# The halo row's output projection behind the first tile's, and three residual loads during the attention

## The edit

The halo row's matmuls stand behind those of tile 0, in banks 6 and 7 instead of 0 and 1; the waits for the end of the attention go to tile 0, the wait for `xh` goes to the step `n2c` 0. The residual loads have a step of their own: those of tiles 0 to 2 come at head step 112 of the 136 of the attention, the others one by one behind the projections.

```diff
         if n == 84:
             out += [("load", 0)]
+        if n == 112:
+            out += [("xrload", 0), ("xrload", 1), ("xrload", 2)]
     out += pv_steps(NQ * 8 - 1) + [("yfin", NQ - 1)]
     assert not mods
-    out += [("oh",), ("n2a", 0)]
     for t in range(NOWN):
-        out += [("op", t), ("n2a", t + 1)]
+        out += [("op", t)] + ([("oh",), ("n2a", 0)] if t == 0 else []) + ([("xrload", t + 3)] if t + 3 < NOWN else []) + [("n2a", t + 1)]
...
                 elif kind == "oh":
-                    q.wait_ge(v_yT, NQ)
-                    q.wait_ge(a_yc, 4 * NCB)
-                    q.wait_ge(v_ws, 32)
                     q.wait_ge(v_A2, 1)
-                    q.wait_ge(a_ex, NQ * 8)
                     for half in range(2):
                         for kc in range(8):
-                            mm = T.matmul(PS[half][0:1, :], yT[:, kc, 2048:2049], wout[:, kc, half * 512:(half + 1) * 512],
+                            mm = T.matmul(PS[6 + half][0:1, :], yT[:, kc, 2048:2049], wout[:, kc, half * 512:(half + 1) * 512],
...
                     if t == 0:
-                        q.wait_ge(v_xh, 2)
+                        q.wait_ge(v_yT, NQ)
+                        q.wait_ge(a_yc, 4 * NCB)
+                        q.wait_ge(v_ws, 32)
+                        q.wait_ge(a_ex, NQ * 8)
...
                     if i == 0:
+                        q.wait_ge(v_xh, 2)
...
-                        V.tensor_tensor(xh[0:1, half * 512:(half + 1) * 512], PS[half][0:1, :],
+                        V.tensor_tensor(xh[0:1, half * 512:(half + 1) * 512], PS[6 + half][0:1, :],
...
-                elif kind == "op":
+                elif kind == "xrload":
                     t = step[1]
                     q.wait_ge(v_ln, LN * NCB)
                     q.wait_ge(a_yc, 4 * NCB)
                     q.wait_ge(v_xm, t - 2)
```

## What the kernel has to compute

```python
x = x + gt1 * (jnp.concatenate([y_na, y_cv], axis=-1) @ w_out[l])
h2 = modulate(rms_norm(x, g_norm2[l]), sh2, sc2)
x = x + gt2 * conv_ffn(h2, w_up[l], ffn_conv_w[l], ffn_conv_b[l], w_down[l])
return rms_norm(x, g_final)
```

## The kernel as it stood

| what | value |
| --- | --- |
| time, median of 3 | 1032.14 us (1031.97 to 1033.59) |
| the profiled execution | 1031.02 us, span 1030.0 us (core 3, the slowest; cores 1020.7 to 1030.0 us) |
| TensorE busy | 880.1 us, 85% |
| VectorE, ScalarE, GpSimd busy | 703.1, 536.3, 358.4 us |
| 470 to 476 us: TensorE busy, granted clock | 5.02 of 6 us, 0.75 |
| 476 to 485 us | 8.27 of 9 us, 1.00 |
| 485 to 500 us | 15.00 of 15 us, 1.00 |
| 538 to 545 us | 1.80 of 7 us, 0.73 |
| eight transposes of a tile at full clock | 0.61 us |

### One profiled run, no edit

How to read it: one execution, slowest core, us unless ns; L and a number is a source line. 1 busy time by engine, 2 the same in 40 slices (tenths; PEclk the granted TensorE clock), 3 DMA queues, 4 the chain that set the end, 5 groups by cost and what they waited for, 6 DMA issues and landing times.

```text
span 1030.0 us, 20024 instructions; the slowest of 8 cores (1020.7 to 1030.0 us)
## 1 busy us (share of the span) xinstructions
PE 880.1 (85%) x6820; PEld 497.8 (48%) x6820; DVE 703.1 (68%) x1092; ACT 536.3 (52%) x861; POOL 358.4 (35%) x399
## 2 busy tenths in 40 slices
PE   0279999898637787587998999999999999999993
PEld 0234444345326676583544555555555555555541
DVE  4345575665465588563897887976866866776786
ACT  1022333424438688584656555555645555555663
POOL 3012023022011112100004655665655655654773
PEclk9999999999867899899998999999999999999997
DMA  8996144143254855903421507015007007000224
GB/s 167 173 207 158 50 111 108 46 112 72 88 96 65 119 68 66 150 4 104 143 82 27 87 2 123 1 26 98 1 1 123 1 1 123 2 1 1 82 82 164
DMA packets 57028, 80.75 MB, mean 78 GB/s; under 512 B 4449, under 2 KB 41569, under 8 KB 56930
## 3 DMA queue, kind: packets, MB, share of 16 engines
q0 software_dynamic: 40512, 41.75, 26.7%
q1 hardware_dynamic: 16418, 37.73, 12.0%
HBM read 99.38 MB, written 8.39 MB: 105 GB/s over the span
## 4 chain that ended last, share of the span: by engine, by line
PE 63%; DVE 12%; DMA 8%; ACT 7%; issue 7%; POOL 1%; DVEq 0%; another core or an unknown queue 0%; ACTq 0%; POOLq 0%; SPq 0%
PE psbig L676 13%; PE psbig L683 13%; PE psbig L697 13%; PE psbig L488 11%; DMA sb_wm<-w_mod 4%; ACT sb_pT L759 4%; DMA sb_wmS<-w_mod 3%; PE psbig L644 3%; PE psbig L571 3%; PE psbig L604 2%; DVE sb_xm L1030 1%; DVE sb_gl L1018 1%; DVE sb_pT L957 1%; DVE sb_xm L992 1%; ACT sb_gl L794 1%
## 5 line engine op out<-in xcount | busy, mean ns | idle before, releaser
L1106 POOL TENSOR_TENSOR sb_vl<-sb_vl,sb_v 128x410 f32<-128x410 f32 (+1 forms) x110 | 120.9, 1099 | 281.2 <-DVE sb_vl L1024 281.2
L697 PE MATMUL psbig<-sb_wdn,sb_hid 128*128 128x512 bf16 x704 | 167.5, 383 | 9.8 <-POOL sb_hid L1113 8.8
L676 PE MATMUL psbig<-sb_h2T,sb_wupg 128*128 128x412 bf16 (+1 forms) x880 | 172.0, 339 | 1.3 <-DVE sb_gl L1021 1.3
L683 PE MATMUL psbig<-sb_h2T,sb_wupv 128*128 128x412 bf16 (+1 forms) x880 | 171.1, 337 | 0.0
L488 PE MATMUL psbig<-sb_hT,sb_win 128*128 128x512 bf16 (+3 forms) x672 | 134.9, 354 | 12.6 <-DVE sb_hT L873 3.6
L759 ACT ACTIVATE sb_pT<-psbig 128x896 bf16<-128x896 f32 (+1 forms) x136 | 117.2, 903 | 52.6 <-PE psbig L604 48.0
L1113 POOL TENSOR_TENSOR sb_hid<-sb_sl,sb_vl 128x410 bf16<-128x410 f32 (+1 forms) x110 | 133.0, 1209 | 23.1 <-POOL sb_vl L1106 22.8
L794 ACT ACTIVATE sb_gl<-psbig,sb_fcb,sb_fcw 128x410 f32<-128x410 f32 (+1 forms) x110 | 75.7, 689 | 101.5 <-PE psbig L676 101.4
L676 PEld LDWEIGHTS psbig<-sb_h2T,sb_wupg 128*128 128x128 bf16 x880 | 86.1, 98 | 76.0 <-issue 3.6
L1030 DVE TENSOR_TENSOR sb_xm<-psbig,sb_xm 128x1024 f32<-128x1024 f32 x96 | 116.0, 1215 | 6.2 <-PE psbig L697 6.1
L683 PEld LDWEIGHTS psbig<-sb_h2T,sb_wupv 128*128 128x128 bf16 x880 | 86.0, 98 | 67.1
(11 more groups left out here) (133 smaller groups left out, 1184.4 us busy)
## 6 DMA issues: line engine op xcount, KB each, us to landing
sb_xt<-x SPq DMA_DIRECT2D x19, 512.0 KB, 5.2
sb_wm<-w_mod POOLq DMA_DIRECT2D x16, 512.0 KB, 7.1
sb_xr<-x SPq DMA_DIRECT2D x16, 512.0 KB, 3.8
out<-sb_xm SPq DMA_DIRECT2D x16, 512.0 KB, 2.6
sb_wupg<-w_up POOLq DMA_DIRECT2D x4, 1024.0 KB, 11.3
sb_wupv<-w_up POOLq DMA_DIRECT2D x4, 1024.0 KB, 15.5
sb_wdn<-w_down POOLq DMA_DIRECT2D x4, 1024.0 KB, 19.7
sb_bst<-btab SPq DMA_DIRECT2D x8, 448.0 KB, 4.7
```

The source lines that it names most:

```text
L676: mm = T.matmul(PS[bg][:, 0:no + 2], wupg[s][:, kc, i * 128:(i + 1) * 128], h2T[:, kc, o0:o0 + no + 2], start=(kc == 0), stop=(kc == 7))
L683: mm = T.matmul(PS[bg + 1][:, 0:no + 2], wupv[s][:, kc, i * 128:(i + 1) * 128], h2T[:, kc, o0:o0 + no + 2], start=(kc == 0), stop=(kc == 7))
L697: mm = T.matmul(PS[b0 + half][:, :], hid[:, i, t * 128:(t + 1) * 128], wdn[s][:, i, half * 512:(half + 1) * 512], start=(i == 0), stop=(i ...
L1106: G.tensor_tensor(vl[k][:, 0:no], vl[k][:, 0:no], v2[k][:, 0:no], ALU.add).then_inc(g_va, 1)
```

## Timing with the edit

Run time stayed within half a per cent, up by 0.23%.

The changed kernel takes 1034.6 us in the median against 1032.1 us of the kernel before on the same chip, a ratio of 1.0023 with a 95% interval of 1.0015 to 1.0030. The ratios here leave out the executions in which a whole die ran at a lower clock.

The account below looks back on a forecast made before the run. TensorE was taken to bound the output projections, without a gap from 485 us, so the third projection's start, 485.0 against 483.80 us, passes to the end: about 1.2 us slower, 1033.4 us, range 1031.7 to 1036.0 us.

Parts of the forecast that it names:

- The path: Output projections: from 485 us TensorE has no gap until the last tile, so any shift of the third projection reaches the end.
- The sum of the shift: Third projection: halo row's transposes at 485.0 against 483.80 us, start about 1.2 us later; TensorE's gap 2.8 us, not 1.62 us.
- The residual loads: Early loads of the residual: they take away a DMA burst that no row shows to be waited for.
- The clock: Third projection behind TensorE's single gap: a lowered clock would make it take 5.0 us and not 3.5 us.
- the strongest way to slower: The single TensorE gap ahead of the halo row's transposes lowers the clock; the time would be 1034.9 us.
- the likeliest case: Whole kernel: 1.2 us slower from the later third projection, 1033.4 us.
- The chances: Whole kernel against before: faster 0.07, within 0.2% 0.57, slower 0.36.

## Afterwards

### Why the prediction was right in its direction and short in its size

The main cause: with the halo row's matmuls behind the first tile's, TensorE stands for 2.85 us on every core ahead of the halo row's transposes, where it stood for 0.93 and 0.69 us in two places before. This shifts all that follows by 1.3 us. And during or soon after that one gap the clock falls from 2.4 to 1.2 GHz on some cores (four of eight in the profiled execution), where 32 matmuls then take 8.4 to 8.8 us instead of 7.08 us. From the end of the first 16 matmuls behind the attention to the gated MLP it takes 71.0 us on every core before, and in the changed kernel 72.3 us on the four cores with full clock and 73.6 to 74.0 us on the other four. With the gap filled by useless matmuls it was 72.3 us on all eight, so only the clock loss was gone, and the kernel took 1.0007 of the time before. With the transposes moved behind the third projection the gap was gone, it was 69.4 us on all eight, and the kernel took 0.9983 of the time before.

- The path. The prediction said that TensorE has no gap behind the third projection until the last tile, so that the start of that projection is the sum. Right: the stage grew by 2.1 us in the mean of the cores and the MLP behind it by nothing (483.9 and 483.7 us).
- The sum of the shift. The forecast was 1.2 us later and a gap of 2.8 us. Measured on core 3: 1.33 us (13.98 to 15.31 us from the first matmul to the third projection) and 2.85 us; 0.08 us of the shift is the clock in the first 16 matmuls. The step that carried the forecast: on ScalarE the halo row's square and square root come ahead of the first tile's, and its scaling behind both, so the early sum of the first tile helps nobody. The order in which ScalarE takes its instructions decided this, not the data; it is read from the step list and the trace, and no run changed that order. The Trainium skill, page "PSUM — Partial Sum Buffer", section "Engine vs sequencer instructions", states that ScalarE's queue is strictly first in, first out; the trace agrees, with ScalarE idle for 13.38 us until 479.40 while the first tile's sum was ready at 476.3.
- The residual loads. The forecast was that nothing is seen to wait for them. Right: moved alone they gave a ratio of 0.9999 (0.9988 to 1.0009).
- The clock. This is the step that failed, in its weight. It was named as the strongest way to slower, with 1034.9 us, but the likeliest case left it out and gave 1033.4 us; the measured 1034.6 us lies near the way to slower. The way to slower was priced as one event that happens or doesn't. In the profiled execution it happened on four of eight cores behind the same gap, and the time is that of the slowest core. The 2.4 us of the ratio lie between the 1.3 us of a core that keeps its clock and the 2.6 to 2.9 us of one that loses it; which core was the last in each execution, and why, the runs don't show. The forecast 1.5 us for the clock was near: 1.3 to 1.7 us by core.
- The chances. "Within 0.2%" was held likelier (0.57) than slower (0.36), and the ratio is 1.0023 with an interval from 1.0015 to 1.0030: at the border, on the slower side.

### What to carry to other kernels

Moving a short dependent chain behind a big block of an in-order engine hides nothing if its consumer keeps its place: move the consumer too. Here one changed number, the transposes one tile later, made a loss of 0.23% a gain of 0.17%. Two waits of 0.9 and 0.7 us were cheaper than the one of 2.85 us in their place: it was longer than both together, and on top it cost clock on about half of the cores. When the metric is the slowest of eight cores, a loss that strikes about half of them belongs in the likeliest case and not only among the ways to be wrong.

### What the runs showed of the hardware that was not expected

After the same gap of 2.85 us the clock stayed full on some cores and fell on others, and not at the same moment. On core 4 of the changed kernel it was at half as the gap ended. On core 5 the matmuls behind the gap began at full speed and only then fell to half, in the middle of dense work. Windows of core 5:

```profile
473.00:476.00 3.00, 0.15 (x2) 0.04 (x2) 1.54 (x3) 2.91 (x6) 0.00 (x0) 1.00 0.17 14
476.00:478.00 2.00, 2.00 (x16) 1.00 (x17) 0.00 (x0) 1.91 (x7) 0.00 (x0) 0.90 0.64 240
478.00:480.00 2.00, 2.00 (x6) 0.70 (x5) 0.00 (x0) 2.00 (x6) 0.00 (x0) 0.50 0.03 10
480.00:482.00 2.00, 2.00 (x8) 0.84 (x7) 0.33 (x1) 0.14 (x1) 0.00 (x0) 0.75 0.00 0
```

In windows of 0.25 us the fall is at 477.6, 1.6 us behind the end of the gap at 475.99. Of the eleven cores that lost clock in the changed kernel and in the one with the new order but late loads, eight lost it in the last 0.8 us of the gap and three 1.5 to 1.6 us behind it. So the penalty can appear at instructions that waited for nothing, behind the gap that it goes with.

The size varies as well: with the new order and the late loads, two of eight cores needed 9.92 and 9.97 us for the 32 matmuls, 2.8 and 2.9 us more than the 7.08 us, and a third 9.61 us for 31 of them (the first record is missing). Windows of one of them (core 3), the gap first:

```profile
483.00:486.00 3.00, 0.25 (x8) 0.28 (x8) 1.54 (x3) 2.91 (x6) 0.00 (x0) 0.85 0.08 30
486.00:488.00 2.00, 2.00 (x9) 0.75 (x7) 0.00 (x0) 1.91 (x8) 0.00 (x0) 0.50 0.70 225
488.00:490.00 2.00, 2.00 (x6) 0.76 (x5) 0.00 (x0) 1.90 (x5) 0.00 (x0) 0.50 0.00 0
490.00:492.00 2.00, 2.00 (x7) 0.65 (x5) 0.00 (x0) 0.00 (x0) 0.00 (x0) 0.52 0.00 0
492.00:494.00 2.00, 2.00 (x11) 0.94 (x10) 1.29 (x2) 0.03 (x1) 0.00 (x0) 1.00 0.00 0
```

Here the clock stayed at half through nearly 6 us of full work. Without the gap, in the kernel before and in the three kernels with short waits or none, 0 of 32 cores lost clock at this place; with it, 11 of 16 did. The Trainium skill, page "TensorE: Matmul & The Clock Gate", section "What's actually happening", says that the activity monitor's window is free-running, and that the moment at which the clock rises therefore depends on where in it the first matmul lands. That cores with the same gap of 2.85 us lose clock or keep it, and at different moments, would fit this for the fall as well; no run here shows the window itself.
